# The MLP's second product: 512 columns and one PSUM bank for each token tile, with the epilogue tile by tile, and the constants in one transfer

### What does this kernel compute?

```python
    for i in range(DEPTH):                       # DEPTH = 2
        ...                                      # mixer: h = h + rmsnorm(mix, post_mix_g[i])
        xn = rmsnorm(h, pre_mlp_g[i])
        f = jnp.square(jax.nn.relu(xn @ w_mlp_in[i])) @ w_mlp_out[i]     # 1024 -> 4096 -> 1024
        h = h + rmsnorm(f, post_mlp_g[i])
        h = h + jax.nn.sigmoid(h @ w_ple_gate[i]) * (p[i] @ w_ple_proj[i])
```

### What was edited?

`down` goes over two halves of 512 output columns (`ch`) and four blocks of 1,024 hidden features (`blk`). Each of the eight token tiles of the half has a PSUM bank of its own for the whole `ch`, and each weight block is 1,024 rows by 512 columns. The copies, squares and norm factors go tile by tile, the latter two tiles at a time. Six of the eight residuals of the second half stand ahead of the loop of `ple`. The gate's weights are loaded in four parts between the last weight blocks. The host lays the constants out in one array, which is loaded behind the first tile of `x`.

```diff
@@ TensorE, mlp
             def down(hf):
-                nc.tensor.wait_ge(v_hid, (l * 2 + hf + 1) * 64)
-                for cb in range(8):
...
-                    for g4 in range(2):
...
-                        for tt in range(4):
-                            t = g4 * 4 + tt
-                            ins = mm_acc(bank(4 + g4)[:, tt * 128:(tt + 1) * 128], [hidT[:, fc, t * 128:(t + 1) * 128] for fc in range(32)],
-                                         [wv[:, fc, :] for fc in range(32)])
-                        ins.then_inc(p_m2, 1)
...
+                for ch in range(2):
+                    for blk in range(4):
+                        i = hf * 16 + 8 + ch * 4 + blk
...
+                        if ch == 0:
+                            nc.tensor.wait_ge(v_hid, (l * 2 + hf) * 64 + (blk + 1) * 16)
+                        first = ch == 0 and blk == 0
+                        if first and hf == 0:
+                            turn_second(8, 4)
+                            turn_second(9, 5)
+                        for tt in range(8):
+                            if first and tt < 4:
+                                nc.tensor.wait_ge(v_hid, (l * 2 + hf) * 64 + 61 + tt)
+                            elif first and hf == 0:
+                                nc.tensor.wait_ge(v_xT, l * 32 + 16 + (9, 10, 15, 16)[tt - 4])
+                            elif blk == 0 and (ch == 1 or hf == 1):
+                                nc.tensor.wait_ge(a_fb, l * 32 + hf * 16 + ch * 8 - 8 + tt + 1)
+                            for fc in range(8):
+                                ins = nc.tensor.matmul(bank(OB[tt]), lhsT=hidT[:, blk * 8 + fc, tt * 128:(tt + 1) * 128], rhs=wb[:, fc, :],
+                                                       start=(blk == 0 and fc == 0), stop=(blk == 3 and fc == 7))
+                            if blk == 3:
+                                ins.then_inc(p_m2, 1)
+                            elif tt == 7:
+                                ins.then_inc(p_blk, 1)
...
@@ ScalarE, mlp
+                for ch in range(2):
+                    for tt in range(8):
+                        k = l * 32 + hf * 16 + ch * 8 + tt
                         nc.scalar.wait_ge(p_m2, k + 1)
...
+                        nc.scalar.copy(out=fbuf[:, tt, ch * 512:(ch + 1) * 512], in_=bank(OB[tt])).then_inc(a_fb, 1)
+                        if hf == 1 and ch == 1:
+                            nc.scalar.wait_ge(a_fb, k + 1)
+                            square_f(l, 8 + tt, tt)
+                            if tt % 2 == 1:
+                                root(tt - 1)
+                            if tt in (3, 4):
+                                turned(l, tt - 3)
+                    if hf == 1 and ch == 0:
+                        cast(l, 0)
+                        cast(l, 1)
...
@@ VectorE, ple
+            for t in range(6):
+                residual(l, 8 + t)
             for t in range(16):
-                if t < 8:
-                    residual(l, 8 + t)
+                if t < 2:
+                    residual(l, 14 + t)
@@ GpSimd's queue
-                    dma(out=wb[:, :, :].rearrange("p a (b c) -> p (a b) c", c=128),
-                        in_=cols(w2_d[l], (j - 8) * 128, 128)).then_inc(d_wA if i % 2 == 0 else d_wB, 16)
-                if i == 25:
-
-                    for nb_ in range(2):
-                        dma(out=wgt[:, :, nb_ * 512:(nb_ + 1) * 512], in_=cols(wg_d[l], nb_ * 512, 512)).then_inc(d_wg, 16)
+                    src = cols(w2_d[l, (j % 4) * 1024:(j % 4 + 1) * 1024], (j - 8) // 4 * 512, 512)
+                dma(out=wb[:, :, :], in_=src).then_inc(d_wA if i % 2 == 0 else d_wB, 16)
+                if 26 <= i < 30:
+
+                    kc = 2 * (i - 26)
+                    dma(out=wgt[:, kc:kc + 2, :], in_=wg_d[l].rearrange("(kc p) c -> p kc c", p=128)[:, kc:kc + 2, :]).then_inc(d_wg, 16)
@@ sync queue
-        for t in range(4):
-            dma(out=h[:, t, :], in_=xv[:, t, :]).then_inc(d_h[t], 16)
-        with nc.allow_non_contiguous_dma(reason="small constant loads"):
-            dma(out=caus[:, :], in_=caus_d).then_inc(d_caus, 16)
-            for l in range(n_layers):
-                dma(out=gcols[:, l, 0, :], in_=pre_mix_d[l].rearrange("(dc p) -> p dc", p=128)).then_inc(d_small, 16)
-                dma(out=gcols[:, l, 1, :], in_=pre_mlp_d[l].rearrange("(dc p) -> p dc", p=128)).then_inc(d_small, 16)
-                dma(out=negb[:, l, :], in_=b_a_d[l].rearrange("(c p) -> p c", p=128)).then_inc(d_small, 16)
-                dma(out=gng[:, l:l + 1], in_=gng_d[l].rearrange("(p o) -> p o", o=1)).then_inc(d_small, 16)
-        for t in range(4, 16):
+        dma(out=h[:, 0, :], in_=xv[:, 0, :]).then_inc(d_h[0], 16)
+        dma(out=small[:, :], in_=small_d).then_inc(d_small, 16)
+        for t in range(1, 16):
             dma(out=h[:, t, :], in_=xv[:, t, :]).then_inc(d_h[t], 16)
```

More of the change, by code:

```diff
@@ L123, in build @@
     w_a2_d = din("w_gla_a2", [DEPTH, 16, 256])
-    b_a_d = din("b_gla_a", [DEPTH, 256])
-    gng_d = din("gla_norm_g", [DEPTH, 128])
     w_out_d = din("w_out", [DEPTH, D, D])
-    pre_mix_d = din("pre_mix_g", [DEPTH, D])
     post_mix_d = din("post_mix_g", [DEPTH, D])
-    pre_mlp_d = din("pre_mlp_g", [DEPTH, D])
     post_mlp_d = din("post_mlp_g", [DEPTH, D])
@@ L136, in build @@
     ident_d = din("ident", [128, 128])
-    caus_d = din("caus", [128, 128])
+    small_d = din("small", [128, DEPTH * 19 + 128])
     out_d = nc.dram_tensor("out", [SEQ, D], F32, kind="ExternalOutput").ap()
@@ L147, in build @@
     ident = sb("ident_sb", [128, 128], BF16)
-    caus = sb("caus_sb", [128, 128], F32)
     onesf = sb("onesf", [128, 128], F32)
-    gcols = sb("gcols", [128, DEPTH, 2, 8], F32)
-    negb = sb("negb", [128, DEPTH, 2], F32)
-    gng = sb("gng", [128, DEPTH], F32)
+    small = sb("small_sb", [128, DEPTH * 19 + 128], F32)
+    gcols = small[:, 0:DEPTH * 16].rearrange("p (l g c) -> p l g c", g=2, c=8)
+    negb = small[:, DEPTH * 16:DEPTH * 18].rearrange("p (l c) -> p l c", c=2)
+    gng = small[:, DEPTH * 18:DEPTH * 19]
+    caus = small[:, DEPTH * 19:DEPTH * 19 + 128]
     ss = sb("ss", [128, 16], F32)
@@ L251, in build @@
     HB = (6, 7, 2, 3)
+    OB = (6, 7, 2, 3, 0, 1, 4, 5)
     PP = [nc.alloc_psum_tensor("pp%d" % i, [128, 1024], F32) for i in range(4)]
@@ L263, in S @@
         return nc.alloc_semaphore(name)
-    d_ident, d_caus, d_small, d_wa2, d_gbc, d_out = S("d_ident"), S("d_caus"), S("d_small"), S("d_wa2"), S("d_gbc"), S("d_out")
+    d_ident, d_small, d_wa2, d_gbc, d_out = S("d_ident"), S("d_small"), S("d_wa2"), S("d_gbc"), S("d_out")
     d_wA, d_wB, d_wglr = S("d_wA"), S("d_wB"), S("d_wglr")
@@ L274, in build @@
     p_v, p_dqk, p_qk, p_pv, p_unit, p_out = S("p_v"), S("p_dqk"), S("p_qk"), S("p_pv"), S("p_unit"), S("p_out")
-    p_m1, p_m2, p_gate, p_proj = S("p_m1"), S("p_m2"), S("p_gate"), S("p_proj")
+    p_m1, p_m2, p_blk, p_gate, p_proj = S("p_m1"), S("p_m2"), S("p_blk"), S("p_gate"), S("p_proj")
     a_fln, a_frs = S("a_fln"), S("a_frs")
@@ L656, in up @@
                                 nc.tensor.wait_ge(v_est, l * 32 + 15)
+                            if hf == 1 and fb == 0 and q < 4:
+                                nc.tensor.wait_ge(a_fb, l * 32 + 8 + q + 1)
                             mm_acc(bank(HB[q % 4]), [wb[:, dc, fc * 128:(fc + 1) * 128] for dc in range(8)],
@@ L660, in down @@
             def down(hf):
-                nc.tensor.wait_ge(v_hid, (l * 2 + hf + 1) * 64)
-                for cb in range(8):
[L663 to L669, removed]
-                    for g4 in range(2):
-                        k = (l * 2 + hf) * 16 + cb * 2 + g4
-                        if hf > 0 or cb > 0:
-                            nc.tensor.wait_ge(a_fb, k - 1)
-                        else:
-                            nc.tensor.wait_ge(v_est, l * 32 + 15)
-                        for tt in range(4):
-                            t = g4 * 4 + tt
-                            ins = mm_acc(bank(4 + g4)[:, tt * 128:(tt + 1) * 128], [hidT[:, fc, t * 128:(t + 1) * 128] for fc in range(32)],
-                                         [wv[:, fc, :] for fc in range(32)])
-                        ins.then_inc(p_m2, 1)
[L681 to L688, removed]
@@ new lines, in down @@
+                for ch in range(2):
+                    for blk in range(4):
+                        i = hf * 16 + 8 + ch * 4 + blk
+                        wb = wbs[i % 2]
+                        if i % 2 == 0:
+                            nc.tensor.wait_ge(d_wA, val_a(l, "mlp%d" % (i // 2)))
+                        else:
+                            nc.tensor.wait_ge(d_wB, val_b(l, "mlp%d" % (i // 2)))
+                        if ch == 0:
[18 more added lines that the diff above has]
+                                ins.then_inc(p_blk, 1)
+                            if first and hf == 0:
```

(77 more changed lines are left out.)

### What does the profiler show before the change?

One profiled execution on the slowest core, in us unless ns is written; L12 is line 12 of the kernel. 1 busy time (PEld: TensorE's weight loads), 2 busy tenths in 40 slices (PEclk: granted clock), 3 DMA queues, 4 the chain that ended last, 5 costly groups with the idle time before them and its releaser, 6 DMA issues.

```text
span 2126.0 us, 45741 instructions; the slowest of 8 cores (2099.6 to 2126.0 us)
## 1 busy us (share of the span) xinstructions
PE 1961.5 (92%) x18640; PEld 1235.8 (58%) x18640; DVE 852.0 (40%) x1110; ACT 946.6 (45%) x1518; POOL 122.4 (6%) x105
## 2 busy tenths in 40 slices
PE   4997899988999999899989869999989999999997
PEld 2455355543449954797444554555434699449953
DVE  3566333237341045202775653331553400550055
ACT  6448365558330034204753573565673200441164
POOL 2000000000000100100010000000000010001100
PEclk9999899889999999999999998996899999999999
DMA  9930011540458644964456200115415676469723
GB/s 211 190 53 2 1 46 56 80 159 11 69 70 81 72 72 78 116 65 63 127 125 149 41 2 1 46 56 80 159 23 75 72 72 72 78 80 108 75 70 119
DMA packets 261261, 166.19 MB, mean 78 GB/s; under 512 B 191008, under 2 KB 248512, under 8 KB 260800
## 3 DMA queue, kind: packets, MB, share of 16 engines
q0 software_dynamic: 189872, 93.97, 35.6%
q1 hardware_dynamic: 71184, 69.30, 10.2%
HBM read 234.15 MB, written 23.07 MB: 121 GB/s over the span
## 4 chain that ended last, share of the span: by engine, by line
PE 74%; ACT 8%; issue 8%; DVE 6%; DMA 3%; SPq 1%; ACTq 0%; DVEq 0%; POOLq 0%
PE pp L322 52%; PE pp L530 6%; PE pp L560 5%; PE pp L549 4%; PE pp L584 3%; DMA wbA<-w_mlp_out 2%; ACT junk L930 1%; DVE sgm L1303 1%; PE pp L630 1%; PE pp L591 1%; ACT ogg L842 1%; DVE orr L1180 1%; DVE tmp L1268 1%; ACT orr L851 1%; DVE mixT L1184 1%
## 5 line engine op out<-in xcount | busy, mean ns | idle before, releaser
L1283 DVE SCALAR_TENSOR_TENSOR hidT<-pp,sqr 128x512 bf16<-128x512 f32 x256 | 175.3, 690 | 436.9 <-ACT sqr L966 436.9
L966 ACT ACTIVATE sqr<-pp 128x512 f32<-128x512 f32 x256 | 152.6, 597 | 261.5 <-PE pp L322 233.5
L322 PE MATMUL pp<-wbA,hidT 128*128 128x128 bf16 x4096 | 234.2, 220 | 11.4 <-DMA wbA<-w_mlp_out 6.3
L322 PE MATMUL pp<-x2T,wbA 128*128 128x512 bf16 x1024 | 228.0, 383 | 16.0 <-DVE hidT L1283 15.2
L322 PEld LDWEIGHTS pp<-wbA,hidT 128*128 128x128 bf16 x4096 | 231.5, 98 | 13.0 <-issue 12.9
L322 PE MATMUL pp<-wbB,hidT 128*128 128x128 bf16 x4096 | 231.5, 219 | 1.4 <-issue 0.8
L322 PEld LDWEIGHTS pp<-wbB,hidT 128*128 128x128 bf16 x4096 | 229.3, 98 | 1.9 <-issue 1.8
L983 ACT COPY fbuf<-pp 128x512 f32<-128x512 f32 x64 | 37.5, 586 | 423.7 <-PE pp L322 423.7
L322 PE MATMUL pp<-x2T,wbB 128*128 128x512 bf16 x1024 | 223.6, 379 | 0.0
L892 ACT ACTIVATE ebf<-pp 128x1024 bf16<-128x1024 f32 (+1 forms) x120 | 121.2, 1010 | 144.9 <-PE pp L560 144.0
L322 PEld LDWEIGHTS pp<-x2T,wbA 128*128 128x128 bf16 x1024 | 100.7, 99 | 140.1 <-issue 22.8
(11 more groups left out here) (140 smaller groups left out, 2432.1 us busy)
## 6 DMA issues: line engine op xcount, KB each, us to landing
h<-x SPq DMA_DIRECT2D x32, 512.0 KB, 11.7
wbA<-w_mlp_in POOLq DMA_DIRECT2D x16, 1024.0 KB, 10.2
wbB<-w_mlp_in POOLq DMA_DIRECT2D x16, 1024.0 KB, 9.0
wbA<-w_mlp_out POOLq DMA_DIRECT2D x16, 1024.0 KB, 12.4
wbB<-w_mlp_out POOLq DMA_DIRECT2D x16, 1024.0 KB, 11.3
Vn<-v_natural SPq DMA_DIRECT2D x16, 768.0 KB, 5.8
h_between<-h SPq DMA_DIRECT2D x16, 512.0 KB, 2.7
h<-h_between SPq DMA_DIRECT2D x16, 512.0 KB, 11.7
```

Of the source, the lines that this page charges most:

```text
L322: ins = nc.tensor.matmul(ps, lhsT=lhs_list[i], rhs=rhs_list[i], start=(i == 0), stop=(i == n - 1))
L966: act_(out=sqr[:, q % 2, :], in_=bank(HB[q % 4]), func=AF.Square).then_inc(a_hsq, 1)
L1283: v.scalar_tensor_tensor(out=hidT[:, fb * 4 + q // 2, (q % 2) * 512:(q % 2 + 1) * 512], in0=bank(HB[q % 4]), scalar=0.0, in1=sqr[:, q % 2, ...
```

### What were the times without the change?

| what (slowest core) | us |
|---|---|
| profiled execution / span of the slowest core | 2127.04 / 2126.0 |
| TensorE busy | 1961.5 (92%) |
| VectorE busy / ScalarE busy | 852.0 / 946.6 |
| first `down` of layer 0, window 637.4 to 756.0: TensorE busy | 118.60 of 118.60 |
| second `down` of layer 0, window 870 to 990: TensorE busy | 112.94 of 120.00 |
| `ple` of layer 0, window 991 to 1078: TensorE busy | 76.92 of 87.00 |
| first 60 us of the kernel: TensorE busy | 30.01 of 60.00 |
| mean granted TensorE clock, core 0 | 0.962 |

### What was predicted before the run?

The prediction took TensorE to bound the kernel in the MLP, through its matmuls and few waits. Savings of 14, 8, 12, 12 and 8 us summed to 54 us, giving 2071 us, range 2048 to 2096 us.

### What happened to the run time?

New time over old: 0.9866, so faster.

| kernel | median us | all executions | ratio to before, 95% interval |
|---|---|---|---|
| before | 2126.07 | 2123.62 to 2129.27 (4) | |
| with the change, first timing | 2102.09 | 2092.16 to 2179.18 (4) | 0.9866 [0.9823, 0.9908] |

What follows compares the result with a forecast made beforehand.

Steps and rivals of the forecast that it cites:

- Wide matmuls: Second MLP product: 2,048 matmuls of 512 columns instead of 8,192 of 128, likely saving some 14 us.
- The waits for weights: Before the MLP products: weight waits and one slow block should largely go with larger packets and four-part gate weights, 8 us.
- The waits for hidT between the products: MLP stage changes: of 19.0 us of hidT waits a third is kept, 12 us counted as saved.
- The gated input: End of each layer: six residuals ahead and norms by tile win about 6 us a layer, 12 us; ScalarE will lag.
- The opening: Kernel start: without small transfers holding up the tiles behind them, TensorE's input waits shrink, counted as 8 us.
- the forecast's 50 us from the bandwidth: Kernel start: the front becomes bound by 208 GB/s, 10.5 MB needing some 50 us against 66 us seen.
- The strongest way to the other side: Second halves' 16 blocks each wait 5.4 us for weights: 86 us cost, about 2157 us; chance of slower 0.03.

### Why was the prediction wrong?

The forecast was 2071 us, from a sum of 54 us. The kernel took 2102.09 us when it was first timed and 2085.04, 2084.73 and 2084.45 us on three later occasions, beside kernels before at 2128 to 2131 us. The three later times lie within the forecast's range of 2048 to 2096 us; the first lies 6 us above it. Two things above all made the kernel faster: matmuls of 512 instead of 128 columns in the second product (15 to 16 us), and weights for that product that no longer come late, because the gate's load is cut into parts (14 us). One thing took much of this back in the first timing: a lower TensorE clock in linear attention (25 us on the slowest core).

**The step that failed first** is one that the sum took for granted: that the stages which the change leaves alone keep their clock. In the first timing linear attention, with its code unchanged, ran at a granted clock of 0.81 on six of eight cores in layer 0 and on two in layer 1. It took 185 to 187 us there instead of 173 to 175 us, and the slowest core had this twice, which is 25 us; without it its 2106.6 us would have been 2082 us, which is where the later traces lie (2083 to 2086 us). For this one execution that is shown. Of the other executions of the first timing only mean clocks are on record; each has cores of the second die (4 to 7) at 0.945 to 0.955, against 0.959 or more on every core of this kernel in the later executions that the ratios compare. What brought it is not shown. In layer 0 it came at 79 us, before the kernel's first MLP matmul, so of the change only the opening had run by then. It was in no trace of the kernel before, and in no trace of the changed kernel or of a part of it on three later occasions, on three different chips; the chip of the first timing isn't on record. One theory was that a single transfer of the constants brings neighbouring cores into step. Step alone is not enough: with neighbours 0.2 to 0.4 us apart at the start of that stage, each counted from its own first instruction, the same kernel kept the full clock. A lower clock also came without the change: the kernel before took 2231 to 2331 us in five executions in which all four cores of one die had a mean clock of 0.84 to 0.91. No trace of one was kept, so whether the 0.81 has the same origin is open, and luck has its part in the first timing. The Trainium skill, TensorE: Matmul & The Clock Gate, section "Seeing it yourself", tells of a peak-current limit that takes a whole die to 13/16 of the clock once three of its cores run dense matmuls, and that it holds as long as the load. The level agrees (0.81). The rest doesn't: from 545 to 975 us, in the MLP of layer 0, all eight cores had a clock of 1.00 with TensorE busy 424 to 430 of 430 us, and in layer 0's linear attention cores 0 and 1 fell while cores 2 and 3 of the same die did not.

**What the change itself is worth** is 43 us on the slowest core (2128.03 to 2085.04 us side by side) and 41 us on the mean one, so the direction and the main causes were right and the sum 11 us too large. Term by term:

- *Wide matmuls, 14 us.* Right. With the matmuls of the changed kernel cut into four again, it took 2099.69 instead of 2084.73 us: 15 us, or 16 us by the ratios to the kernel before. This is the larger of the two main causes of the gain.
- *The waits for weights, 8 us.* Mis-sized: 14 us. The forecast added up one core's waits and named larger packets as a cause beside the gate's load in parts. With the gate's weights loaded in four parts, and nothing else changed in the kernel before, TensorE's waits for these weights fell from 1.4 to 9.8 us a core to 1.7 us at most, and the time fell by 14 us (ratio 0.9934). The short packets stayed in that kernel, so they weren't the cause. The reason for the larger size: the waits hit the cores unevenly, the second products of the second halves lasting 115.2 to 124.2 us, and the metric is the slowest core, whichever that is. The mean core gained 9 us, close to the forecast's 8. And behind each of the seven waits of 3.2 to 5.4 us the granted clock was 0.50 for a few us: one block took 17.23 instead of 14.46 us after a wait of 3.57 us.
- *The waits for hidT between the products, 12 us.* Misread. The 19.0 us that the trace of before puts down to hidT hold two waits of 7.6 us, which lie inside the first product; the row of that product says so (15.2 us in the group of matmuls that read x2T and wbA), and they are still there in the changed kernel. Between the products stood 2.3 us ahead of the second `down` and 2.2 us behind it, in each layer, and now 0.2 and 0.2: 8 us in all. In the first halves nothing was won beyond the width (the gap and the product together took 118.1 us, before as well as with narrow matmuls in the new order).
- *The gated input, 12 us.* Mis-sized: 4 us. From its first gate matmul to its last it took 81.1 us in each layer and now takes 79.1 us at full clock. Of the steps of 5.3 us, set by the residual on VectorE, two are left where seven stood in layer 0, and from the fourth tile on a step is 4.76 us. But the first two steps grew from 12.1 to 13.8 us together, because what bounds the start has moved to ScalarE: copies, squares and norm factors of the last tiles stand ahead of the cast of the third tile in its queue, and TensorE waits 2.53 us for that cast and about 1.7 us in three smaller waits. The forecast saw that ScalarE would lag, and gave it no price. The start itself, which the forecast counts here, comes 2.0 us earlier a layer and stands in the term above.
- *The opening, 8 us.* Mis-sized: 0 to 4 us. The single transfer alone in the kernel before changed nothing (ratio 0.9994, interval 0.9984 to 1.0005); taken out of the changed kernel it cost 3.6 and 2.6 us, with intervals that overlap. The small transfers had hidden a second bound: the weights of the first projection land only at about 29 us, and TensorE now waits 6.3 us for them. And from there on it needs 2.17 us a tile, in both kernels; the forecast's 50 us from the bandwidth never became the bound.

The strongest way to the other side, every block waiting for its weights, didn't occur: in no trace of the changed kernel does TensorE wait for a block of the second product's weights.

### What carries over to other kernels?

Before a wait's total goes into a sum, look in which group of instructions it stands: most of a releaser's time can be from another stage. A wait for a load that hits the cores unevenly is worth more on the slowest of eight than on the mean one (14 against 9 us here); look first for a large transfer that shares the queue with it. Look also at the clock behind a wait, since the wait can be paid twice. When busy time grows while work shrinks, compare the granted clock by stage and by core before looking for a cause in the code, and time such a kernel on more than one occasion.

### What was not expected of the hardware?

- A third level of the granted clock, 0.81, over some 160 us of linear attention on pairs of neighbouring cores (0 and 1, 4 and 5, 6 and 7), which made wide matmuls last 436 instead of 379 ns. Traces show it on one of four occasions, and not in the MLP, where TensorE was busy 430 of 430 us on most cores.
- Some waits are followed by slower matmuls: after a wait of 3.57 us the granted clock was 0.50 (1.2 GHz) for 5.8 us, and the block took 17.23 instead of 14.46 us. Five of the eight cores of the kernel before had such a stretch in the second product; with the gate's weights in parts none had.
- Four narrow matmuls with the same stationary weights cost 4 times 55.9 ns against 215.8 ns for one wide, at the full clock, with the weight load hidden in both cases.
